# Token scaling one pair ahead, bias band matmuls after four projections, expert numbers on VectorE

## The diff under test

ScalarE's order becomes: squares of pairs 0 and 1, with pair 0 scaled between tiles 2 and 3, and then each pair scaled before the squares of the next one. VectorE makes its factors in matching places. The band matmuls stand ahead of projection 4. The expert numbers are made on VectorE, those of the first two tiles ahead of the row places and the rest later. The 32-row results are added to DRAM ahead of the 128-row ones, each as soon as its own part is there.

```diff
@@ SyncE
-            sp.wait_ge(sem("eid"), 7)
+            sp.wait_ge(sem("eid"), 1)
...
             sp.wait_ge(sem("routing"), ROUTING["experts"])
+            sp.wait_ge(sem("eid"), 2)
@@ GpSimd
-            pool.wait_ge(sem("routing"), ROUTING["tiles"])
-            over_e = cmp[0:1, :].rearrange("p (j e) -> p j e", e=NE)
-            nc.gpsimd.tensor_tensor(over_e, cst("iota")[0:1, :].unsqueeze(2).broadcast_to([1, CAP, NE]), endt[0:1, :].unsqueeze(1).broadcast_to([1, CAP, NE]), ALU.subtract).then_inc(sem("eid"), 1)
-            pool.wait_ge(sem("eid"), 1)
-            nc.gpsimd.tensor_scalar(cmp[0:1, :], cmp[0:1, :], 0.0, None, ALU.is_ge).then_inc(sem("eid"), 1)
-            for k, w in enumerate((8, 4, 2, 1)):
-                pool.wait_ge(sem("eid"), 2 + k)
-                dst = over_e[:, :, 0:w] if w > 1 else eid_f[0:1, :].unsqueeze(2)
-                nc.gpsimd.tensor_tensor(dst, over_e[:, :, 0:w], over_e[:, :, w:2 * w], ALU.add).then_inc(sem("eid"), 1)
-            pool.wait_ge(sem("eid"), 6)
-            nc.gpsimd.tensor_scalar(eid[0:1, :], eid_f[0:1, :], float(NE - 1), None, ALU.min).then_inc(sem("eid"), 1)
...
-                pool.wait_ge(sem("ye_a"), t * 4 + 2 * s + 4)
-                pool.wait_ge(sem("ye_v"), t * 2 + s + 2)
+                pool.wait_ge(sem("ye_a"), t * 4 + 2 * s + 3)
                 pool.wait_ge(sem(f"ye_out{1 - s}"), t * 32 + 48 + 32 * s)
                 pool.wait_ge(sem("sum_idx"), n + 1)
                 pool.sem_inc(sem("seen"), 1)
+                pool.indirect_dma_start(out=acc4, ..., in_=ysm[s], in_offset=None, compute_op=ALU.add).then_inc(sem(f"ye_out{s}"), 16)
+                pool.wait_ge(sem("ye_a"), t * 4 + 2 * s + 4)
+                pool.wait_ge(sem("ye_v"), t * 2 + s + 2)
+                pool.sem_inc(sem("seen"), 1)
                 pool.indirect_dma_start(out=acc_d, ..., in_=ysb[s], in_offset=None, compute_op=ALU.add).then_inc(sem(f"ye_out{s}"), 16)
-                pool.indirect_dma_start(out=acc4, ..., in_=ysm[s], in_offset=None, compute_op=ALU.add).then_inc(sem(f"ye_out{s}"), 16)
@@ ScalarE
                 for i in tiles_of(g):
+                    if i == 3:
+                        scale_tokens(0)
...
             squares_of(0)
-            for g in range(5):
-                if g < 4:
-                    squares_of(g + 1)
-                scale_tokens(g)
+            squares_of(1)
+            for g in range(2, 5):
+                scale_tokens(g - 1)
+                squares_of(g)
+            scale_tokens(4)
@@ TensorE
             pe.wait_ge(sem("hT"), TILES)
-            pe.wait_ge(sem("oh_in"), 16)
-            R = BUCKETS + 1
-            for h in range(H):
-                pe.wait_ge(sem("early"), 2 + h)
-                nc.tensor.matmul(ps[4 + h][:, 0:384], rbw[0:R, h * P:(h + 1) * P], oh[0:R, 0:384], start=True, stop=True).then_inc(sem("band_ps"), 1)
...
+            R = BUCKETS + 1
             for g in range(G_MIX):
+                if g == 4:
+                    pe.wait_ge(sem("oh_in"), 16)
+                    for h in range(H):
+                        pe.wait_ge(sem("early"), 2 + h)
+                        nc.tensor.matmul(ps[4 + h][:, 0:384], rbw[0:R, h * P:(h + 1) * P], oh[0:R, 0:384], start=True, stop=True).then_inc(sem("band_ps"), 1)
@@ VectorE
-                if i % 2 == 0 and i // 2 + 2 < 5:
-                    inverse_of(i // 2 + 2)
+                if i in (2, 4, 6):
+                    inverse_of(i // 2 + 1)
...
-            dve.sem_inc(sem("routing"), 1)
+            def expert_numbers(a, n):
+                full = cmp[:, 0:n * NE].rearrange("p (j e) -> p j e", e=NE)
+                step(V.tensor_tensor(full, endt.unsqueeze(1).broadcast_to([P, n, NE]), cst("iota")[:, a:a + n].unsqueeze(2).broadcast_to([P, n, NE]), ALU.is_le))
+                step(V.tensor_reduce(eid_f[:, a:a + n], full, AX, ALU.add))
+                V.tensor_scalar(eid[:, a:a + n], eid_f[:, a:a + n], float(NE - 1), None, ALU.min).then_inc(sem("eid"), 1)
+            expert_numbers(0, 2)
             step(V.tensor_tensor(base, endt, ntl, ALU.subtract))
...
-            dve.wait_ge(sem("eid"), 7)
             step(V.tensor_scalar(cmp[:, 0:CAP], ps[4][:, 0:CAP], 0.0, cst("dump"), ALU.is_equal, ALU.mult))
...
+            expert_numbers(2, CAP - 2)
...
             rows(0, 0)
+            dve.wait_ge(sem("eid"), 2)
```

More of the change, by code:

```diff
@@ L476, in build @@
         NV_TOTAL = 16 * 9
-        ROUTING = {"counts": 1, "tiles": 2, "slots": 3, "group": 5, "pair": 6, "experts": 7, "ids": 8, "gates": 9, "slot_gates": 10}
+        ROUTING = {"counts": 1, "slots": 2, "group": 4, "pair": 5, "experts": 6, "ids": 7, "gates": 8, "slot_gates": 9}
         SUMMED = [(f"x_in{i}", 32) for i in range(5)] + [("x1_in", 32), ("x1_more", 80), ("wout_in0", 64), ("wout_in1", 64)]
@@ L755, in add_rows @@
                 pool.sem_inc(sem("seen"), 1)
+                pool.indirect_dma_start(out=acc4, out_offset=bass.IndirectOffsetOnAxis(ap=sum_cur[:, 2 * s + 1:2 * s + 2], axis=0),
+                                        in_=ysm[s], in_offset=None, compute_op=ALU.add).then_inc(sem(f"ye_out{s}"), 16)
+                pool.wait_ge(sem("ye_a"), t * 4 + 2 * s + 4)
+                pool.wait_ge(sem("ye_v"), t * 2 + s + 2)
+                pool.sem_inc(sem("seen"), 1)
                 pool.indirect_dma_start(out=acc_d, out_offset=bass.IndirectOffsetOnAxis(ap=sum_cur[:, 2 * s:2 * s + 1], axis=0),
                                         in_=ysb[s], in_offset=None, compute_op=ALU.add).then_inc(sem(f"ye_out{s}"), 16)
-                pool.indirect_dma_start(out=acc4, out_offset=bass.IndirectOffsetOnAxis(ap=sum_cur[:, 2 * s + 1:2 * s + 2], axis=0),
-                                        in_=ysm[s], in_offset=None, compute_op=ALU.add).then_inc(sem(f"ye_out{s}"), 16)
             turns = pool.value_load(more_i[0:1, 0:1], min_val=1, max_val=PAIRS - 1)
```

## The computation

```python
h = rmsnorm(x, norm1_w)                                  # 1056 tokens, D = 1024
dq, dk, dv, hq, hf, hi, hgate = split_proj(h @ w_in)     # 7 x 512 columns
o_da = rmsnorm(attend(q, k, v, lam), da_subln_w) * (1 - lam_init)   # T5 bias rel_bias[t5_bucket(n)]
o_hg, s_new = hgrn2_mixer(hq, hf, hi, hgate, lb, s0, chunk, hg_norm_w)
x = x + concat([o_da, o_hg]) @ w_out
x = x + hier_moe(rmsnorm(x, norm2_w), ...)               # 16 experts, 2 a token, by router
y = rmsnorm(x, final_norm_w)
```

## The kernel as it stood

| | us |
|---|---|
| median of 3 runs | 1393.15 |
| lowest, highest | 1388.79, 1394.34 |
| the profiled execution | 1391.75 |
| its span | 1389.9 |
| TensorE matmuls busy in it | 1221.7 (88%) |
| VectorE, ScalarE, GpSimd busy | 616.6, 368.0, 148.1 |

### One profiled run, no edit

The page is one execution under the profiler, slowest core; times in us unless marked ns, Lnnn a source line. Parts: engine busy times, 40 slices in busy tenths (PEclk is TensorE's granted clock), DMA queues, the critical chain, the costliest instruction groups (busy, mean ns, idle before and its releaser), DMA issues.

```text
span 1389.9 us, 24145 instructions
## 1 busy us (share of the span) xinstructions
PE 1221.7 (88%) x9239; PEld 878.0 (63%) x9239; DVE 616.6 (44%) x1450; ACT 368.0 (26%) x749; POOL 148.1 (11%) x305
## 2 busy tenths in 40 slices
PE   6999997989999899997877887999799499999990
PEld 5666785767668788774545555455355288878870
DVE  4001414445345554746768685654733621121114
ACT  4020201122112124233546464223122111111113
POOL 4000000000000002012000010100000223433310
PEclk9899998999999899999999999999999689999995
DMA  7021001010020204568887989899996399999957
GB/s 236 8 79 32 31 31 46 31 33 31 0 89 5 63 1 137 173 230 316 307 294 293 314 285 315 294 352 309 363 302 250 127 321 297 297 304 308 299 132 268
DMA packets 155671, 264.19 MB, mean 190 GB/s; under 512 B 13116, under 2 KB 72548, under 8 KB 155572
## 3 DMA queue, kind: packets, MB, share of 16 engines
q1 hardware_dynamic: 142260, 226.11, 48.0%
q0 software_dynamic: 10944, 30.39, 8.2%
q10 hardware_dynamic: 2368, 6.36, 1.3%
HBM read 231.22 MB, written 31.59 MB: 189 GB/s over the span
## 4 chain that ended last, share of the span: by engine, by line
PE 69%; DVE 13%; SPq 7%; issue 4%; DMA 4%; ACT 3%; another core or an unknown queue 1%; POOL 0%; DVEq 0%; POOLq 0%; ACTq 0%
PE bank L1135 16%; PE bank L1138 13%; PE bank L1569 10%; SPq L565 5%; DVE arena L1832 5%; PE bank L1589 4%; PE bank L1184 4%; PE bank L1418 3%; PE bank L1263 2%; PE bank L1304 2%; DMA arena<-in_cache_k_dram 2%; PE bank L1370 1%; PE bank L1348 1%; PE bank L1584 1%; DMA arena<-in_x_prompt_dram 1%
## 5 line engine op out<-in xcount | busy, mean ns | idle before, releaser
L1135 PE MATMUL bank<-arena 128*128 128x352 f32 x768 | 241.0, 473 | 0.0
L1135 PEld LDWEIGHTS bank<-arena 128*128 128x128 f32 x768 | 148.2, 196 | 81.7 <-issue 8.1
L1138 PE MATMUL bank<-arena 128*128 128x256 f32 (+1 forms) x864 | 195.7, 384 | 0.7 <-issue 0.7
L1138 PEld LDWEIGHTS bank<-arena 128*128 128x128 f32 (+1 forms) x864 | 155.3, 183 | 33.2 <-issue 5.6
L1832 DVE STREAM_TRANSPOSE arena<-arena 128x512 f32<-128x512 f32 x256 | 156.0, 675 | 24.2 <-DMA arena<-in_cache_k_dram 23.9
L1569 PEld LDWEIGHTS bank<-arena 128*128 128x128 f32 x1024 | 142.2, 192 | 9.2 <-issue 9.2
L1569 PE MATMUL bank<-arena 128*128 128x160 f32 x1024 | 143.2, 301 | 1.9 <-DVE arena L2174 1.9
L1418 PE MATMUL bank<-arena 128*128 128x512 f32 x256 | 118.2, 605 | 0.9 <-ACT arena L964 0.9
L1263 PE MATMUL bank<-arena,tab 128*32 128x256 f32 x1024 | 68.6, 413 | 30.3 <-DVE arena L1832 20.4
L820 ACT ACTIVATE arena<-bank 128x352 f32<-128x352 f32 x48 | 22.2, 463 | 236.2 <-PE bank L1135 236.2
L1418 PEld LDWEIGHTS bank<-arena 128*128 128x128 f32 x256 | 46.4, 191 | 53.1 <-issue 53.0
(11 more groups left out here) (361 smaller groups left out, 1523.2 us busy)
## 6 DMA issues: line engine op xcount, KB each, us to landing
arena<-in_cache_k_dram SPq DMA_DIRECT2D x256, 256.0 KB, 4.9
arena<-in_cache_v_dram SPq DMA_DIRECT2D x256, 256.0 KB, 3.9
arena<-in_expert_w_dram SPq DMA_DIRECT2D x48, 1024.0 KB, 8.6
arena<-in_w_in_dram SPq DMA_DIRECT2D x14, 1024.0 KB, 5.0
out_dram<-arena SPq DMA_DIRECT2D x12, 512.0 KB, 4.5
arena<-in_x_prompt_dram SPq DMA_DIRECT2D x4, 1024.0 KB, 9.2
arena<-in_w_out_dram ACTq DMA_DIRECT2D x8, 512.0 KB, 5.7
rows_scratch<-arena POOLq DMA_DIRECT2D x8, 512.0 KB, 5.2
```

What stands on the lines that cost most here:

```text
L1135: mm = nc.tensor.matmul(bank(g)[:, 0:N3], w[:, k, c * P:(c + 1) * P], hT[:, k * TOK + n * N3:k * TOK + (n + 1) * N3], start=(k == 0), stop ...
L1138: mm = nc.tensor.matmul(bank(g)[0:ROWS[c], 0:256], tok(hT, k, c), w[:, k, :], start=(k == 0), stop=(k == KC - 1))
```

## A guess before measuring

TensorE was taken to set the end almost everywhere once the opening is over. The terms 4.0 + 1.9 + 0.5 + 1.2 gave 7.6 us saved, of which 7.2 was taken: 1386.0 us, range 1381.5 to 1390.5.

## On the chip

The edit hardly moved the run time (-0.38%).

The changed kernel took 1387.09 us (median of 12 runs, 1378.98 to 1389.93) beside 1390.36 for the kernel before (12 runs, 1384.23 to 1395.31). The ratio, which is that of the means of the runs, is 0.9962 with a 95% interval of 0.9944 to 0.9979: on 1390.36 that is 5.3 us less, between 2.9 and 7.8. The two medians lie 3.3 apart. The profiled span is 1388.1 us.

What follows compares the result with a forecast made beforehand.

Steps and rivals of the forecast that it cites:

- a gain of over 0.5%: Whole kernel: faster by over 0.5% was given a chance of 0.5, within 0.5% 0.47, slower 0.03.
- The clock of the opening: Opening: TensorE's 10.2 us at half speed lose 5.1; moving the band matmuls behind four projections saves 4.0 us.
- What pulls the clock down: Opening: before the fall TensorE ran the 32-row token tile, a pause for VectorE and the first band matmul, 33 of 128 partitions.
- Scaling earlier: Opening: transposing matmuls start some 1.2 us earlier and the 0.68 pause ahead of the fifth tile goes; 1.9 us saved together.
- Routing: Routing stage: three added VectorE operations cost 0.7 us, but GpSimd's work beside its chain goes; 0.5 us saved in sum.
- The end: Last scatters: the second scatter's issue of 1.55 us leaves the path, its landing may overlap less; 1.2 us saved.
- Carried to the end: After the opening: the chain runs through TensorE's projections, so what the opening saves is carried to the end.

## Review

### Why the prediction was right, and where its sum was too high

The direction and the time came out (1387.09 us for 1386.0). The forecast gain, 7.2 us, lies inside the measured 2.9 to 7.8, but near its upper end; the middle is 5.3, or 0.38%, where a gain of over 0.5% had been given the somewhat larger chance. That the time itself was met so closely is in part luck: the forecast started from the 1393.15 us of three runs, and twelve runs of the kernel before gave 1390.36, from which 7.2 less is 1383.2.

The main cause of the gain is that three small things add up: less time at half clock in the opening (1.7 us lost to it, where four traces with the bands in the old place lost 3.0 on the mean), token scaling that starts some 1.2 us earlier, and about 2 to 3 us less in the expert stage. Timed alone, the expert numbers with the scatters gave a ratio of 0.998 (0.996 to 0.9999), the moved bands 0.9984 (0.9967 to 1.0001), the scaling order 0.9991 (0.997 to 1.0011); their product is 0.9955, and the whole change measured 0.9962. So within the noise they add up. The forecast had the clock as the largest piece by far; timed alone, the expert stage gave 2.8 us and the moved bands 2.2, and the timings do not tell these two apart.

- **The clock of the opening, forecast to give 4.0 us: the mis-sized term.** The forecast took 10.2 us at half speed from one trace, 5.1 us lost, and left 1.1 for a shorter fall. The mechanism was right: with the bands moved, the projections start at 2.4 GHz and the clock falls once, behind the bands, for 3.4 us, which costs 1.7. But 10.2 us was the worst case. The unchanged kernel, profiled again, spent 3.4 us at half speed; a kernel with the same opening also 3.4, one with the bands in the old place and the new scaling 6.8. Over these four traces the mean is 5.95 us, 3.0 lost; moving the bands then saves 1.3 us. Timed alone it gave 2.2, not clear of zero.
- **What pulls the clock down.** The forecast named the small tile, the pause and the band matmuls of 33 rows. The rows matter as far as eight traces show: with the same matmuls fed by 128 rows the clock did not fall at the bands in either of two traces, and it fell within them or up to 0.7 us behind them in all six traces with 33. The small tile and the pause can do it without the bands: with 128 rows and the bands 20 us away it once fell there, for 3.4 us.
- **Scaling earlier, forecast to give 1.9.** TensorE began at 10.67 instead of 11.83, as forecast. The other part of the term, the pause of 0.68 us ahead of the fifth tile, was a trait of one trace: of the five traces with the old order only the first has it (0.05 us at most in the others). The transposes end at 29.90 to 30.63 us in those five and at 28.59 to 29.96 in the three with the new order, on the mean 1.3 us earlier. Timed alone it gave 1.3, too little to stand clear of the noise.
- **Routing, forecast to give 0.5.** The matmuls that wait for the row places began 9.7 us after the first counting matmul in all five traces with GpSimd's version and 8.6 us after it in all three with VectorE's: 1.1 us saved. VectorE's three operations cost about 0.5, but the operations that ran beside GpSimd got faster, one of them from 0.96 to 0.17. To the first matmul of the experts it took 28.1 to 28.2 us in the five, 27.3 in the changed kernel and 26.5 in the two others, so 0.8 to 1.6 less.
- **The end, forecast to give 1.2.** The time from the last VectorE result to the read-back fell from 8.1 to 7.2 us, and to 6.9 in the trace with only the expert stage changed. An issue of 1.55 and a gap of 0.30 left the path, but the wait behind the last issue grew: from 3.8 us (1360.76 to 1364.54) to 4.8 (1357.90 to 1362.73). That the larger scatter is now the last one explains this, but was not tested by itself.
- **Carried to the end.** The forecast held that what the opening saves is carried to the end, as the chain runs through TensorE. The mean of the runs allows it; in the one pair of traces it failed. There 7.1 us of lead at the end of the projections shrank to 0.9 at the first counting matmul, behind the stage of the cache pages. That stage took 460.2 us before and 466.5 after, with TensorE busy for 387.8 and 394.0 us of it and idle for the same 72.4 to 72.5. The loss is TensorE's clock, and not waiting for pages: 4.5 us of it went in two places, near 1000 and 1040 us, where the changed kernel ran at half clock and the kernel before did not. Six more traces, with the same code there, took 460.6 to 464.7 us. The two longest of the eight belong to the two kernels with the whole change (one of them with bands of 128 rows); their mean granted clock in the stage was 0.94, and 0.95 or 0.96 in the rest. Whether the change brings this about, or two traces happened to have it, stays open.

### What to carry to other kernels

A stretch at low clock is to be priced from several traces of the same program: here the same opening lost 1.7 us in two traces and 5.1 in another. A short pause read from one trace is no safer: the one of 0.68 us here was gone when the same kernel was profiled again. Where a short matmul with few rows stands at a fall of the clock, feeding it all 128 rows with zeros is a change of two lines; in the old order it left the clock at full in the one trace taken, and a gain in time was not shown. Small operations of two engines that run side by side are to be looked at together: moving work to the busier engine made that engine's chain 1.1 us shorter here.

### What the runs showed of the hardware

- The clock fell while TensorE had no idle time at all: in the changed kernel its matmuls were busy for 1.00 of each microsecond from 48 to 53 us, and at 52.2 the granted clock went from 2.4 to 1.2 GHz, behind 2.8 us of matmuls of 33 rows. The same columns fed by 128 rows left it at 2.4 GHz. The Trainium skill says in "TensorE: Matmul & The Clock Gate", section "Part 1: The HAM clock gate (the "warmup" mystery)", that the gate follows how busy TensorE has been. Here it was busy throughout and the clock fell all the same, behind 33 rows and not behind 128; the measurement goes before the rule.
- The same program ran between 1382.73 and 1393.74 us in 35 runs on one chip. The spread goes with the clock: the ten fastest of them (mean 1385.3 us) had a mean granted clock of 0.951, the ten slowest (1392.3 us) one of 0.945.
- The opening of that program alone differed by 3.3 us between two traces (a matmul just behind it began at 81.78 and at 78.45), about what 6.8 us more at half clock cost (3.4).
